# First gate projection at the last head's end, memory value groups kept apart, absorbed queries copied by ACT, output in chunk sweeps scaled on leaving PSUM

## The chip, the cores and the metric

The kernel runs on the 8 cores of one Trainium2 chip as one program; the cores do not talk to each other. Each core computes 1024 of the 8192 rows of the output (every eighth block of 128 rows). The metric is the device time of the slowest core in microseconds (us).

## The reference, cut to what matters

One decoder layer on a residual stream x of 8192 x 2048. Three mixers run side by side on h = RMSNorm(x); the change touches the parts around the attention's end, the memory branch and the output:

```
h   = rmsnorm(x, g_pre)
y_b = latent_attention(...) * silu(h @ W_zB)          # 16 heads, causal; gate z_B
kv  = rmsnorm(mem, mem_norm_g) @ w_mem_kv             # 256 memory tokens -> keys, values
s   = q_m . k_m * 512**-0.5 ; p = softmax(s)          # 4 memory heads of 512
y_m = (p @ v_m) * silu(h @ W_zM)
p_n = y_n @ w_branch[n] ; gates = sigmoid(h @ w_gate + b_gate)
out = sum_n(gates_n * p_n) @ w_out
y   = x + rmsnorm(out, g_post)
```

The kernel never forms q_m: it multiplies W_qM with the memory keys ("absorbed" queries), which gives a 2048 x 256 matrix per memory head, and multiplies h with that.

## The kernel before, in words

**Scheduling.** `Sched` takes operations in program order for five queues (pe, act, dve, pool, sp). Each engine runs its own list strictly in that order, and a semaphore wait is put before an operation wherever it reads or overwrites what another engine touches. So the order of the `sc.add` calls is the order of the work, and a wait holds up everything behind it on the same engine. Weights come in pieces of 128 x 2048 by DMAs that POOL issues (`load_piece`, L323) into a ring of buffers (`WStream`); `next()` issues the pieces for which the ring has room. PSUM is eight banks of 128 x 512 float32. `next_pair` deals out the pairs 0-1, 2-3, 4-5 in turn, `single` the banks 6 and 7 in turn.

**Stages on each core.** 0 to about 420 us: latents of all rows. To about 1696: 16 attention heads. Then 16 gate projections z_B with the memory keys mixed in (`proj`, `mem_k`), the memory values and eight gates z_M (`mem_v`, `gate_m`), the memory attention (`absorb_units`, `mem_scores`, `mem_sums`, `mem_values`), the gMLP branch, the merge of the three branches from about 2440, and from 3115 the output projection with the norm and the residual.

**Last head's end.** A head's third pass has 15 steps: scores (L786, L792), exp on ACT (L804), a `min` with the mask on DVE in the last three (L813), and the product with the values (L828) one step behind. In head 15 the eight tiles of h's second half are loaded by SP from the start of that pass and scaled by DVE (`scale_stg`, L915) in steps 5 to 12, each ahead of that step's `min`. After the last step `emit_final` divides on DVE (L838, L840), PE transposes (L850) and DVE copies (L853). Then DVE squares the memory tokens (`msq`, L1043, 128 x 4096) and PE starts z_B's first projection (L312, 32 matmuls of 512 columns), behind which the column sums `mm_ssm` (L1056) read `msq`.

**Memory stage.** `mem_v(c)` accumulates four pieces into banks 6 and 7; after every fourth, DVE copies both banks out (L1093). The order is mem_v(2c), gate_m(c), mem_v(2c+1). `absorb_units` makes eight units of 8 matmuls of 128 x 256 (L1114) into alternating single banks, copied out scaled by ACT (L1120) and DVE (L1122) in turn. `mem_scores` (L1141) waits for all eight copies. `mem_sums` sums the exponentials (L1155) and takes reciprocals on DVE (L1160), with two units between any two of them; `mem_values` (L1175) makes four products, each followed on DVE by two multiplications (L1179 out of PSUM, L1180).

**Output.** For each 128-row block j and each group of 512 columns 16 matmuls accumulate (`out_mm`, L1407), all of which wait for all 16 tiles of the merged activations `mg`. Groups 0 and 1 run over all j and are copied to SBUF by DVE (L1419) and squared by ACT (L1421). Then groups 2 and 3 run per j: squares (L1429), sum, root and reciprocal (L1433 to L1436), and for each half row a multiplication by the reciprocal and g_post (L1440), the addition of x (L1443) and a store.

Of the kernel before, what the change touches and what calls it, by code (L numbers as in the profile page):

```python
# [24 lines left out]
PC = {}  # L25
# [232 lines left out]
def build():  # L258
# [400 lines left out]
    place("rt1", 143, 2)  # L659
    maskb = v3(161, 8, 128)  # L660
# [256 lines left out]

    MSC = float(512.0 ** -0.5)
# [5 lines left out]
    for i in range(8):  # L924
        pl_z += [PC["memv"] + 2 * i, PC["zm"] + i, PC["memv"] + 2 * i + 1]
# [28 lines left out]

    def mixed(hd, wh, wr):
# [10 lines left out]
    for g, s in enumerate(all_steps):  # L966
# [24 lines left out]
        if 1 <= hd < 9:  # L991
            if i == 0:
                load_stg(hd - 1)
            if i == n_ab:
                scale_stg(hd - 1)
# [20 lines left out]
    def next_pair():  # L1016
        return 2 * rot("pp", 3)

    def single():
        return 6 + rot("sg", 2)  # L1020

    def proj(ws, act3, act_regs, parts=(range(16),)):
        w, wr = ws.next()
        w3 = w.rearrange("p (k c) -> p k c", k=16)
        b = next_pair()
        for ks in parts:
            sc.add("pe", lambda h, ks=ks: mm32(b, w3, act3, h, ks), reads=(wr,) + tuple(act_regs[ks.start:ks.stop]), writes=pregs(b))
        return b
# [15 lines left out]
    for c in range(16):  # L1044
        b = proj(wsz, hT, HT, (range(8), range(8, 12), range(12, 16)) if c == 0 else (range(16),))
# [50 lines left out]
    for c in range(8):  # L1096
        mem_v(2 * c)
        gate_m(c)
        mem_v(2 * c + 1)
    wsq = wsz  # L1100

    def absorb_units(hm):
        pcs = [wsq.next(q) for q in range(4)]
        units = []
        for q in range(8):
            def unit(q=q):
# [12 lines left out]
                if q % 2:  # L1119
# [12 lines left out]
    def mem_scores(hm):  # L1132
        A_, pm_ = Ah[hm % 2], pms[hm % 2]
        for mb in range(2):
            b = next_pair()

            def mm_sm(h, mb=mb, b=b):
                ins = None
                for k in range(16):
# [4 lines left out]
            sc.add("pe", mm_sm, reads=tuple(("Ah", hm % 2, q) for q in range(8)) + HT, writes=pregs(b))  # L1144
# [19 lines left out]
    def mem_values(hm):  # L1164
        pm_ = pms[hm % 2]
        for dc in range(4):
            c = hm * 4 + dc
            b = next_pair()
# [211 lines left out]
    NY = 4  # L1380
# [34 lines left out]
    for grp in range(2):  # L1415
        for j in range(8):
            bank = (grp * 8 + j) % 8
            out_mm(j, grp, bank)
            sc.add("dve", lambda h, j=j, grp=grp, bank=bank: h.tensor_copy(out=obuf[:, j, grp * 512:(grp + 1) * 512], in_=ps[:, bank, :]),  # L1419
                   reads=pregs(bank, 1), writes=(("obuf", j, grp),))  # L1420
            sc.add("act", lambda h, j=j, grp=grp: h.activation(out=junk[:, 0:512], in_=obuf[:, j, grp * 512:(grp + 1) * 512], func=AF.Square,  # L1421
                                                             accum_out=oss[:, 4 * j + grp:4 * j + grp + 1]),
                   reads=(("obuf", j, grp),), writes=("junk", "oss"))
    for j in range(8):
        b = 2 * (j % 4)
        pj = j % NY
        for half in range(2):
            out_mm(j, 2 + half, b + half)
            sc.add("act", lambda h, j=j, half=half, b=b: h.activation(out=junk[:, 0:512], in_=ps[:, b + half, :], func=AF.Square,  # L1429
                                                                    accum_out=oss[:, 4 * j + 2 + half:4 * j + 3 + half]),  # L1430
                   reads=pregs(b + half, 1), writes=("junk", "oss"))
        c8, c10 = 64 + j, 80 + j
        sc.add("dve", lambda h, j=j, c8=c8: h.reduce_sum(out=stat[:, c8:c8 + 1], in_=oss[:, 4 * j:4 * j + 4], axis=AX.X), reads=("oss",), writes=(("o8", j),))  # L1433
        sc.add("act", lambda h, c8=c8: h.activation(out=stat[:, c8:c8 + 1], in_=stat[:, c8:c8 + 1], func=AF.Sqrt, bias=EPS, scale=1.0 / D),
               reads=(("o8", j),), writes=(("o8", j),))
        sc.add("dve", lambda h, c8=c8, c10=c10: h.reciprocal(out=stat[:, c10:c10 + 1], in_=stat[:, c8:c8 + 1]), reads=(("o8", j),), writes=(("o10", j),))  # L1436
        for hf in range(2):
            hs = slice(hf * 1024, hf * 1024 + 1024)
            src = obuf[:, j, :] if hf == 0 else pair(b)
            sc.add("dve", lambda h, src=src, hs=hs, pj=pj, c10=c10: h.scalar_tensor_tensor(out=yo[pj][:, hs], in0=src, scalar=stat[:, c10:c10 + 1], in1=gpb[:, hs],  # L1440
                                                                                   op0=ALU.mult, op1=ALU.mult),
                   reads=(("obuf", j, 0), ("obuf", j, 1), ("o10", j), "gpb") + (pregs(b) if hf else ()), writes=(("yo", pj, hf),))
            sc.add("dve", lambda h, hs=hs, pj=pj: h.tensor_tensor(out=yo[pj][:, hs], in0=yo[pj][:, hs], in1=xob[pj][:, hs], op=ALU.add),  # L1443
                   reads=(("yo", pj, hf), ("xob", pj)), writes=(("yo", pj, hf),))
# [26 lines left out]
```

How the kernel before makes its waits and increments, by code:

```python
        def run(e, h):  # L224
            for op in by_eng[e]:
                for s, v in op.waits:
                    h.wait_ge(sems[s], v)
                if op.dma:
                    op.fn(h, sems["dma:" + op.key])
                else:
                    ins = op.fn(h)
                    if op.needed:
                        ins.then_inc(sems["eng:" + e], 1)
            if e == "sp":
                for s, v in final_waits:
                    h.wait_ge(sems[s], v)
# [21 lines left out]
def build():  # L258
# [63 lines left out]
        def fn(h, sem, idx=idx, dst_ap=dst_ap):  # L322
            h.dma_start(out=dst_ap, in_=wts[idx]).then_inc(sem, 16)
# [60 lines left out]
        place(nm, 177 + i, 1)  # L384
    cqn = v3(181, 4, 1024)
    place("cqn", 181, 8)
    CQN = ("cqn",)
    Tq = v2(197, 1024, F32)
    place("Tq0", 197, 4)
    place("Tq1", 197, 4)
    rstd_o = v2(201, 1024, F32)
    place("rstd_o", 201, 4)
    sc.dma("sp", lambda h, sem: h.dma_start(out=small[:], in_=small_d[:, :]).then_inc(sem, 16), "small", 1, writes=("small",))
    posi = stat[:, 128:192].bitcast(I32)
    sc.dma("sp", lambda h, sem: h.dma_start(out=posi, in_=pos_tm[:, :]).then_inc(sem, 16), "posi", 1, writes=("posi",))
    sc.add("dve", lambda h: h.memset(ones[:], 1.0), writes=("ones",))
# [7 lines left out]
            def fn(h, sem, q=q):  # L405
                h.dma_start(out=v2(114 + 16 * b + 16 // parts * q, 512 * per), in_=xaT[n][:, q * per * 512:(q + 1) * per * 512]).then_inc(sem, 16)
```

## Time and profile before

| | us |
|---|---|
| median of the 3 runs shown | 3503.81 |
| lowest and highest of them | 3240.55, 3646.15 |
| profiled execution, time | 3240.4 |
| its span, slowest core | 3238.5 |
| its span, fastest core | 3231.2 |
| PE busy, slowest core | 3136.9 |

The span runs from the first to the last instruction of the slowest core. The profiled execution's time is 1.9 us longer than its span. The rows further down all come from that execution. PE is TensorE, DVE VectorE, ACT ScalarE, POOL GpSimd, SP the queue that issues the other DMAs; a line number such as L312 is that of the kernel before.

### The profile page before, as it was taken

The page shows a single profiled execution, that of the slowest core. Times are in us where ns is not written, and L with a number is a line of the kernel's source. Part 1 is how long each engine was busy: PE and PEld are TensorE (multiplying, and loading weights), DVE is VectorE, ACT ScalarE, POOL GpSimd, SP SyncE. Part 2 cuts the span into 40 slices and gives each one's busy share as a digit, 9 for nine tenths or more (in the row PEclk, how much of TensorE's full clock was granted, in tenths as well). Part 3 has the DMA queues.
Part 4 walks back from the last instruction along what each step waited for, and adds up shares of the span by engine and source line. Part 5 has one row for each costly group of instructions (what it writes and reads, how often), then busy time and mean ns, then how long its engine had stood idle before and what let it go on. Part 6 is the DMA issues. An engine that isn't in the chain of part 4 may idle for free.

```text
span 3238.5 us, 61861 instructions; the slowest of 8 cores (3231.2 to 3238.5 us)
## 1 busy us (share of the span) xinstructions
PE 3136.9 (97%) x25408; PEld 1926.5 (59%) x25408; DVE 1181.8 (36%) x2246; ACT 1020.9 (32%) x1211; POOL 154.0 (5%) x292
## 2 busy tenths in 40 slices
PE   5999999999999999999999998999999999999998
PEld 3555577777777777777775444444444444444443
DVE  5444454444444444444451004326143111111115
ACT  3565444444444444444442111111110000000012
POOL 1000000000000000000001110000000000000010
PEclk8999999999999999999999999999999999999999
DMA  9555300000000000000047785245443444444485
GB/s 164 97 99 89 66 8 15 15 15 15 15 15 8 8 8 8 8 8 8 16 102 119 130 135 87 46 85 98 74 81 67 76 75 78 78 75 76 78 169 156
DMA packets 49811, 208.08 MB, mean 64 GB/s; under 512 B 5888, under 2 KB 6016, under 8 KB 46336
## 3 DMA queue, kind: packets, MB, share of 16 engines
q0 software_dynamic: 41472, 174.15, 32.0%
q1 hardware_dynamic: 8064, 29.99, 3.3%
q8 instruction: 207, 3.39, 0.4%
q14 instruction: 68, 0.56, 0.1%
HBM read 369.85 MB, written 8.39 MB: 117 GB/s over the span
## 4 chain that ended last, share of the span: by engine, by line
PE 91%; DVE 3%; DMA 3%; issue 1%; ACT 1%; POOL 0%; DVEq 0%; SPq 0%; ACTq 0%; POOLq 0%
PE ps L312 24%; PE ps L1355 10%; PE ps L828 8%; PE ps L786 8%; PE ps L792 8%; PE ps L762 7%; PE ps L742 7%; PE ps L517 4%; PE ps L1407 3%; PE ps L1232 3%; DMA AR<-xaT 2%; PE ps L1141 2%; PE ps L713 1%; PE ps L1087 1%; PE ps L1038 1%
## 5 line engine op out<-in xcount | busy, mean ns | idle before, releaser
L804 ACT ACTIVATE AR<-ps 128x768 bf16<-128x768 f32 (+1 forms) x656 | 603.6, 920 | 668.7 <-PE ps L792 595.8
L312 PE MATMUL ps<-AR 128*128 128x512 bf16 x3584 | 788.3, 380 | 1.8 <-DVE AR L1179 1.8
L312 PEld LDWEIGHTS ps<-AR 128*128 128x128 bf16 x3584 | 350.2, 98 | 421.7 <-issue 5.0
L828 PE MATMUL ps<-AR 128*128 128x129 bf16 x4608 | 373.2, 221 | 8.2 <-DVE AR L767 5.2
L786 PE MATMUL ps<-AR 128*128 128x256 bf16 (+2 forms) x2176 | 358.6, 279 | 1.8 <-DVE AR L728 0.9
L792 PE MATMUL ps<-AR 128*128 128x256 bf16 (+2 forms) x2176 | 358.4, 279 | 0.0
L828 PEld LDWEIGHTS ps<-AR 128*128 128x128 bf16 x4608 | 303.5, 98 | 73.7 <-issue 10.5
L1355 PE MATMUL ps<-AR 128*128 128x512 bf16 x1536 | 340.9, 380 | 0.0
L517 PE MATMUL ps<-AR 128*128 128x512 bf16 x1024 | 268.1, 391 | 35.1 <-DMA AR<-xaT 35.1
L762 PE MATMUL ps<-AR 128*128 128x128 bf16 x4096 | 289.8, 220 | 4.6 <-DVE AR L585 3.7
L762 PEld LDWEIGHTS ps<-AR 128*128 128x128 bf16 x4096 | 259.9, 98 | 56.9 <-issue 6.9
L742 PE MATMUL ps<-AR 128*128 128x512 bf16 x1024 | 284.0, 380 | 1.9 <-DVE AR L746 1.9
L746 DVE CAST AR<-ps 128x512 bf16<-128x512 f32 x256 | 176.7, 690 | 254.0 <-PE ps L742 254.0
L1355 PEld LDWEIGHTS ps<-AR 128*128 128x128 bf16 x1536 | 150.8, 98 | 181.8 <-issue 2.1
L323 POOL DMA_DIRECT2D AR<-wts x256 | 135.7, 532 | 2567.9 <-PE ps L828 1266.9
L767 DVE CAST AR<-ps 128x512 bf16<-128x512 f32 x256 | 177.5, 693 | 219.2 <-PE ps L762 213.2
L1336 ACT ACTIVATE AR<-ps,smallc 128x1024 f32<-128x1024 f32 x48 | 53.5, 1114 | 604.4 <-PE ps L312 604.4
L792 PEld LDWEIGHTS ps<-AR 128*128 128x128 bf16 x2176 | 198.8, 98 | 54.6
L518 PE MATMUL ps<-AR 128*128 128x64 bf16 x1024 | 200.6, 196 | 0.0
L517 PEld LDWEIGHTS ps<-AR 128*128 128x128 bf16 x1024 | 102.7, 100 | 161.3 <-issue 49.9
L786 PEld LDWEIGHTS ps<-AR 128*128 128x128 bf16 x2176 | 173.5, 98 | 9.4 <-issue 2.7
L1361 DVE TENSOR_TENSOR AR<-ps,AR 128x1024 f32<-128x1024 f32 x32 | 39.2, 1225 | 375.3 <-PE ps L1355 375.3
(158 smaller groups left out, 2317.6 us busy)
## 6 DMA issues: line engine op xcount, KB each, us to landing
AR<-wts POOLq DMA_DIRECT2D x256, 512.0 KB, 5.1
AR<-xaT POOLq DMA_DIRECT2D x14, 2048.0 KB, 15.5
AR<-xoT SPq DMA_DIRECT2D x16, 512.0 KB, 4.8
AR<-xo SPq DMA_DIRECT2D x8, 1024.0 KB, 10.7
y<-AR SPq DMA_DIRECT2D x16, 512.0 KB, 6.7
AR<-xaT POOLq DMA_DIRECT2D x8, 512.0 KB, 29.8
AR<-rows SPq DMA_DIRECT2D x12, 256.0 KB, 5.7
AR<-wcA POOLq DMA_DIRECT2D x4, 576.0 KB, 16.9
```

What stands on the lines that cost most here:

```text
L312: ins = h.matmul(ps[:, out_pair_b + half, :], w3[:, k, :], act3(k)[:, half * 512:(half + 1) * 512], start=(k == 0), stop=(k == 15))
L517: h.matmul(ps[:, bank, :], xs, wca[:, k, 0:512], start=(k == 0), stop=(k == 15))
L518: ins = h.matmul(ps[:, kr, b * 64:(b + 1) * 64], xs, wca[:, k, 512:576], start=(k == 0 and (u >= NQ or b == 0)), stop=(k == 15), skip_grou ...
L742: ins = h.matmul(ps[:, b, :], wh[:, k, 256:384], ckvn[:, k, t * 512:(t + 1) * 512], start=(k == 0), stop=(k == 3))
L746: sc.add("dve", lambda h: h.tensor_copy(out=kT[:, t * 512:(t + 1) * 512], in_=ps[:, b, :]), reads=pregs(b, 1), writes=(("kT", t),))
L762: ins = h.matmul(ps[:, b, bi * 128:(bi + 1) * 128], ckvn[:, k, blk * 128:(blk + 1) * 128], wh[:, k, 384:512], start=(k == 0), stop=(k == 3))
L767: sc.add("dve", lambda h: h.tensor_copy(out=vaug[:, t * 4:(t + 1) * 4, 0:128], in_=ps[:, b, :].rearrange("p (a b) -> p a b", a=4)), reads= ...
L786: h.matmul(ps[:, sb + r, i * n:(i + 1) * n], kT[:, kb * 128:(kb + 1) * 128], q_[:, c0:c1], start=(i == 0), stop=False, skip_group_check=True)
L792: ins = h.matmul(ps[:, sb + r, i * n:(i + 1) * n], kpe2[:, kb * 128:(kb + 1) * 128], r_[:, c0:c1], start=False, stop=True, skip_group_chec ...
L804: sc.add("act", lambda h: h.activation(out=pT[pt][:, :, 0:w], in_=ps[:, sb:sb + 2, 0:w], func=AF.Exp), reads=pregs(sb), writes=(("pT", pt),))
L828: ins = h.matmul(ps[:, ob, o:o + 129], pT[pt][:, r, i * n + (j - s["jl"]) * 128:i * n + (j - s["jl"] + 1) * 128], vaug[:, kb, :], start=(k ...
L1355: ins = h.matmul(ps[:, b2 + half, :], w3[:, k, :], yfn(k)[:, half * 512:(half + 1) * 512], start=(k == 0), stop=(k == 15))
```

## The change: what it does

1. **Last head's end.** In the last step, ahead of that step's own product with the values, PE does the first half (k 0 to 7) of z_B's first projection, into banks 4 and 5; the second half follows that product, and the final transposes come after it. The stage's loop then starts with `mm_ssm` on PE. `msq` keeps its place behind the last copy L853 on DVE.
2. **Memory values.** The order becomes mem_v(2c), mem_v(2c+1), gate_m(c), and the list of weight pieces with it.
3. **Absorbed queries.** ACT makes all eight copies of a memory head. `mem_scores` is split in two operations, k 0 to 11 (which waits for six copies) and k 12 to 15. The fourth product of `mem_values` goes to banks 6 and 7 instead of the next pair. With 1. this shifts which pair later calls get.
4. **Output.** Group 0 is done in two sweeps over all eight j, k 0 to 11 and then k 12 to 15, each waiting only for its own tiles and pieces. All groups are squared by ACT out of PSUM and then multiplied by g_post by DVE out of PSUM. The last part multiplies by the reciprocal and adds x in one operation per half row.

`NEARLY` is 8, so the loads and scalings of h keep their order; `rt0` is placed and not used.

```diff
-        pl_z += [PC["memv"] + 2 * i, PC["zm"] + i, PC["memv"] + 2 * i + 1]
+        pl_z += [PC["memv"] + 2 * i, PC["memv"] + 2 * i + 1, PC["zm"] + i]
...
+    def proj(ws, act3, act_regs, parts=(range(16),), b=None, later=None):
+        w, wr = ws.next(0 if later is None else 3)
+        w3 = w.rearrange("p (k c) -> p k c", k=16)
+        b = next_pair() if b is None else b
+        for ks in parts:
+            if later is not None and ks.start > 0:
+                later.append(lambda ks=ks: sc.add("pe", lambda h: mm32(b, w3, act3, h, ks), reads=(wr,) + tuple(act_regs[ks.start:ks.stop]), writes=pregs(b)))
+                continue
+            sc.add("pe", lambda h, ks=ks: mm32(b, w3, act3, h, ks), reads=(wr,) + tuple(act_regs[ks.start:ks.stop]), writes=pregs(b))
+        return b
...
         for s in ([all_steps[g - 1]] if g else []) + ([s] if g + 1 == len(all_steps) else []):
+            if g + 1 == len(all_steps) and s is all_steps[g]:
+                rest_z = []
+                zb0 = proj(wsz, hT, HT, (range(8), range(8, 12), range(12, 16)), 4, rest_z)
             ob = emit_pv(s)
             if s["last"]:
                 pend[g + 2] = emit_final(s, ob)
+    for un in rest_z:
+        un()
     for g in sorted(pend):
         pend[g]()
...
-        b = proj(wsz, hT, HT, (range(8), range(8, 12), range(12, 16)) if c == 0 else (range(16),))
+        b = zb0 if c == 0 else proj(wsz, hT, HT)
...
     for c in range(8):
         mem_v(2 * c)
+        mem_v(2 * c + 1)
         gate_m(c)
-        mem_v(2 * c + 1)
...
-                if q % 2:
+                if True:
                     sc.add("act", lambda h: h.activation(out=dst, in_=ps[:, bank, :], func=AF.Copy, scale=MSC), reads=pregs(bank, 1), writes=(("Ah", hm % 2, q),))
...
+            for k0 in (0, 12):
+                ks = range(k0, 12 if k0 == 0 else 16)
+                sc.add("pe", lambda h, f=mm_sm, ks=ks: f(h, ks), reads=tuple(("Ah", hm % 2, q) for q in range(ks.start // 2, ks.stop // 2)) + HT, writes=pregs(b))
...
-            b = next_pair()
+            b = next_pair() if dc < 3 else 6
...
+    def out_part(j, grp, bank, ks):
+        def mm(h):
+            ins = None
+            for k in ks:
+                ins = h.matmul(ps[:, bank, :], mg(k)[:, j * 128:(j + 1) * 128], wop[grp * 4 + k // 4][0].rearrange("p (k c) -> p k c", k=4)[:, k % 4, :],
+                               start=(k == 0), stop=(k == 15))
+            return ins
+        sc.add("pe", mm, reads=tuple(("mg", k) for k in ks) + tuple({wop[grp * 4 + k // 4][1]: None for k in ks}), writes=pregs(bank, 1))
+
+    def out_sq(j, grp, bank):
+        sc.add("act", lambda h: h.activation(out=junk[:, 0:512], in_=ps[:, bank, :], func=AF.Square, accum_out=oss[:, 4 * j + grp:4 * j + grp + 1]),
+               reads=pregs(bank, 1), writes=pregs(bank, 1) + ("junk", "oss"))
+
+    def out_mul(j, grp, bank):
+        cs = slice(grp * 512, (grp + 1) * 512)
+        dst, reg = (obuf[:, j, cs], ("obuf", j, grp)) if grp < 2 else (yo[j % NY][:, cs], ("yo", j % NY, 1))
+        sc.add("dve", lambda h: h.tensor_tensor(out=dst, in0=ps[:, bank, :], in1=gpb[:, cs], op=ALU.mult), reads=pregs(bank, 1) + ("gpb",), writes=(reg,))
+
+    for ks in (range(12), range(12, 16)):
         for j in range(8):
-            bank = (grp * 8 + j) % 8
-            out_mm(j, grp, bank)
...
+            out_part(j, 0, j, ks)
+            if ks.start:
+                out_sq(j, 0, j)
+                out_mul(j, 0, j)
+    for j in range(8):
+        out_mm(j, 1, j)
+        out_sq(j, 1, j)
+        out_mul(j, 1, j)
     for j in range(8):
...
             out_mm(j, 2 + half, b + half)
+            out_sq(j, 2 + half, b + half)
+            if half == 0:
+                out_mul(j, 2, b)
         c8, c10 = 64 + j, 80 + j
         sc.add("dve", lambda h, j=j, c8=c8: h.reduce_sum(out=stat[:, c8:c8 + 1], in_=oss[:, 4 * j:4 * j + 4], axis=AX.X), reads=("oss",), writes=(("o8", j),))
+        out_mul(j, 3, b + 1)
...
-            src = obuf[:, j, :] if hf == 0 else pair(b)
-            sc.add("dve", lambda h, src=src, hs=hs, pj=pj, c10=c10: h.scalar_tensor_tensor(out=yo[pj][:, hs], in0=src, scalar=stat[:, c10:c10 + 1], in1=gpb[:, hs],
-                                                                                   op0=ALU.mult, op1=ALU.mult),
...
-            sc.add("dve", lambda h, hs=hs, pj=pj: h.tensor_tensor(out=yo[pj][:, hs], in0=yo[pj][:, hs], in1=xob[pj][:, hs], op=ALU.add),
...
+            src = obuf[:, j, :] if hf == 0 else yo[pj][:, hs]
+            sc.add("dve", lambda h, src=src, hs=hs, pj=pj, c10=c10: h.scalar_tensor_tensor(out=yo[pj][:, hs], in0=src, scalar=stat[:, c10:c10 + 1], in1=xob[pj][:, hs],
+                                                                                   op0=ALU.mult, op1=ALU.add),
```

## Rows read from the trace of the kernel before

**Rows 1.** Page, part 1: busy time of each engine over the span.

```profile
PE 3136.9 (97%) x25408; PEld 1926.5 (59%) x25408; DVE 1181.8 (36%) x2246; ACT 1020.9 (32%) x1211; POOL 154.0 (5%) x292
```

**Rows 2.** What PE waited for, whole span: us in total, times, longest.

```profile
PE ps L1114 <- DVE AR L1122: 5.5, 4, 4.1
PE ps L1087 <- DVE AR L1093: 5.4, 3, 1.8
...
PE ps L1407 <- DVE AR L1365: 3.5, 1, 3.5
...
PE ps L1155 <- DVE AR L1179: 2.7, 3, 0.9
PE ps L312 <- DVE AR L1179: 1.8, 2, 0.9
...
PE ps L1114 <- DVE AR L1093: 1.8, 1, 1.8
...
PE ps L1232 <- DVE AR L1179: 0.9, 1, 0.9
...
PE ps L1141 <- ACT AR L1120: 1.1, 1, 1.1
```

**Rows 3.** Timeline, last head's end: start, us, engine, line, idle before and releaser.

```profile
1688.62 2.48 DVE L915 SCALAR_TENSOR_TENSOR AR<-AR,smallc 128x1024 bf16<-128x1024 f32 x2 [6.26 <-DMA AR<-xoT]
...
1691.85 2.49 PE L828 MATMUL ps<-AR 128*128 128x129 bf16 x24 [2.95 <-DVE AR L813]
...
1695.67 0.37 PE L850 MATMUL ps<-identb,AR 128*128 128x128 bf16 x2 [1.34 <-DVE AR L840]
...
1696.36 2.28 DVE L1043 TENSOR_TENSOR AR<-AR 128x4096 bf16<-128x4096 bf16 x1
...
1704.51 1.91 PE L1056 MATMUL ps<-AR,ones 128*128 128x256 bf16 x16
```

**Rows 4.** Windows: stretch, us, busy of PE, PEld, DVE, ACT, POOL, clock, DMA, GB/s.

```profile
1692.50:1699.30 6.80, 5.46 (x27) 2.76 (x28) 3.92 (x7) 0.00 (x0) 1.59 (x3) 0.50 0.73 112
1857.00:1864.00 7.00, 5.26 (x25) 2.28 (x24) 1.38 (x2) 1.02 (x1) 1.59 (x3) 1.00 0.77 129
...
1992.90:1999.70 6.80, 5.84 (x28) 4.08 (x29) 5.28 (x6) 0.60 (x1) 0.00 (x0) 0.50 0.01 2
...
3115.80:3119.20 3.40, 3.40 (x10) 1.24 (x9) 0.00 (x0) 0.00 (x0) 2.20 (x5) 0.51 1.05 322
...
60.00:75.00 15.00, 0.43 (x2) 0.19 (x3) 11.25 (x31) 1.52 (x4) 0.00 (x0) 0.53 1.02 168
```

**Rows 5.** The chain that ended last: start, us, instructions of one line.

```profile
1706.41 27.63 PE ps L312 x128
...
3115.12 112.37 PE ps L1407 x512
```

**Rows 6.** Busy time by stretch: the memory value projections.

```profile
1846.00:1930.00 84.00, 76.84 (x361) 34.96 (x360) 5.91 (x9) 8.19 (x8) 12.19 (x23) 1.00 0.85 138
```

**Rows 7.** Timeline, memory attention, heads 0 and 1.

```profile
1930.49 0.60 ACT L1120 ACTIVATE AR<-ps 128x512 bf16<-128x512 f32 x1 [4.42 <-PE ps L1114]
...
1982.49 3.62 PE L1175 MATMUL ps<-AR 128*128 128x512 bf16 x16
...
1987.56 1.22 DVE L1179 TENSOR_TENSOR AR<-ps,AR 128x1024 bf16<-128x1024 f32 x1
...
1987.85 1.91 PE L1114 MATMUL ps<-AR 128*128 128x256 bf16 x16
...
1989.49 1.22 DVE L1179 TENSOR_TENSOR AR<-ps,AR 128x1024 bf16<-128x1024 f32 x1
...
1993.86 8.43 PE L1114 MATMUL ps<-AR 128*128 128x256 bf16 x48 [4.10 <-DVE AR L1122]
```

**Rows 8.** Timeline, the end of the last row block.

```profile
3228.97 0.16 DVE L1436 RECIPROCAL stat<-stat 128x1 f32<-128x1 f32 x1 [0.40 <-ACT stat L1434]
...
3233.28 1.23 DVE L1443 TENSOR_TENSOR AR<-AR 128x1024 f32<-128x1024 f32 x1
```

More of the change, by code:

```diff
@@ L659, in build @@
     place("rt1", 143, 2)
+    rt0 = v2(179, 512, F32)
+    place("rt0", 179, 2)
     maskb = v3(161, 8, 128)
@@ L916, in scale_stg @@
                                                      in1=rstd_o, op0=ALU.mult, op1=ALU.mult), reads=(("stg", i), "rstd_o", "small"), writes=(("hT", k),))
+    NEARLY = 8
     MSC = float(512.0 ** -0.5)
@@ L953, in build, with next_pair, single @@
         place(("ym", k), 32 + 2 * k, 2)
+    def next_pair():
+        return 2 * rot("pp", 3)
+    def single():
+        return 6 + rot("sg", 2)
+    def proj(ws, act3, act_regs, parts=(range(16),), b=None, later=None):
[8 more added lines that the diff above has]
+        return b
     def mixed(hd, wh, wr):
@@ L981, in build @@
             if i == n_ab:
-                for k in range(8, 16):
+                for k in range(NEARLY, 16):
                     load_stg(k)
-                wsz.prefetch(6)
+                wsz.prefetch(NEARLY - 2)
                 sc.dma("pool", lambda h, sem: h.dma_start(out=v2(189, 4096), in_=memT[:, :]).then_inc(sem, 16), "memn", 1, writes=("memn",))
-            if i >= n_ab + 5 and i - n_ab - 5 < 8:
-                scale_stg(8 + i - n_ab - 5)
+            if i >= n_ab + 5 and i - n_ab - 5 < 16 - NEARLY:
+                scale_stg(NEARLY + i - n_ab - 5)
         if hd == 0 and i >= 4 and i < 12:
@@ L990, in build @@
             sc.add("dve", lambda h, sl=sl: h.reciprocal(out=rstd_o[:, sl], in_=rstd_o[:, sl]), reads=("rstd_o",), writes=("rstd_o",))
-        if 1 <= hd < 9:
+        if 1 <= hd < 1 + NEARLY:
             if i == 0:
@@ L1011, in build @@
                 pend[g + 2] = emit_final(s, ob)
+    for un in rest_z:
+        un()
     for g in sorted(pend):
         pend[g]()
[L1016 to L1024, printed above, removed]
-        b = next_pair()
-        for ks in parts:
-            sc.add("pe", lambda h, ks=ks: mm32(b, w3, act3, h, ks), reads=(wr,) + tuple(act_regs[ks.start:ks.stop]), writes=pregs(b))
-        return b
     def mem_k(c):
@@ L1135, in mem_scores, with mm_sm @@
             b = next_pair()
-            def mm_sm(h, mb=mb, b=b):
+            def mm_sm(h, ks, mb=mb, b=b):
                 ins = None
-                for k in range(16):
+                for k in ks:
                     for half in range(2):
@@ L1143, in mm_sm @@
                 return ins
-            sc.add("pe", mm_sm, reads=tuple(("Ah", hm % 2, q) for q in range(8)) + HT, writes=pregs(b))
+            for k0 in (0, 12):
+                ks = range(k0, 12 if k0 == 0 else 16)
+                sc.add("pe", lambda h, f=mm_sm, ks=ks: f(h, ks), reads=tuple(("Ah", hm % 2, q) for q in range(ks.start // 2, ks.stop // 2)) + HT, writes=pregs(b))
             sc.add("act", lambda h, mb=mb, b=b: h.activation(out=pm_[:, mb, :], in_=pair(b), func=AF.Exp), reads=pregs(b), writes=(("pm", hm % 2, mb),))
@@ L1167, in mem_values @@
             c = hm * 4 + dc
-            b = next_pair()
+            b = next_pair() if dc < 3 else 6
             t_ = tmpb[dc % 2]
@@ L1414, in build @@
         load_xob(j)
-    for grp in range(2):
-        for j in range(8):
-            bank = (grp * 8 + j) % 8
-            out_mm(j, grp, bank)
[L1419 to L1423, printed above, removed]
+    def out_part(j, grp, bank, ks):
+        def mm(h):
+            ins = None
+            for k in ks:
+                ins = h.matmul(ps[:, bank, :], mg(k)[:, j * 128:(j + 1) * 128], wop[grp * 4 + k // 4][0].rearrange("p (k c) -> p k c", k=4)[:, k % 4, :],
[10 more added lines that the diff above has]
+    for ks in (range(12), range(12, 16)):
+        for j in range(8):
+            out_part(j, 0, j, ks)
[6 more added lines that the diff above has]
+        out_mul(j, 1, j)
     for j in range(8):
```

6 lines of the change are left out of this document (1 added, 5 removed).

## The prediction

> **What bounds the kernel now.** First the page's busy times: PE is busy for 3136.9 us of a span of 3238.5 us, 97%, and no other engine for more than 59% [rows 1]. So only two things can move the time: PE's stops, and stretches in which PE runs at half clock. The change adds and removes no matmul. All that PE stood still is 3238.5 - 3136.9 = 101.6 us, 3.1%; a gain of more than 2% (65 us) would need two thirds of it, and the places that the change touches hold far less.
>
> Second, the list of what PE waited for [rows 2]. Seven of its rows lie in code that the change touches: 5.5 us for copies of absorbed queries by DVE, 5.4 and 1.8 us for copies of the memory values, 3.5 us for the last merged tile before the output, 2.7, 1.8 and 0.9 us for the multiplications after the memory products, and 1.1 us for a copy by ACT. They sum to 22.7 us.
>
> Third, the timeline at the last head's end [rows 3]. The reader is to see which product with the values waits. PE stops for 2.95 us and then does 24 matmuls of L828, three steps in one. So it waits at the first of the last three steps: its mask operation stands on DVE behind two scalings of h (L915) that started only at 1688.62, after 6.26 us for their load. A second stop of 1.34 us lies ahead of the transposes.
>
> Fourth, the granted clock after stops [rows 4]. It is 1.00 (2.4 GHz) nearly everywhere. After the stop of 2.95 us it is 0.50 (1.2 GHz) for 6.8 us, after one of 4.10 us [rows 7] for 6.8 us, after one of 3.5 us for 3.4 us; around a stop of 7.00 - 5.26 = 1.74 us it stays at 1.00. So three of these four stops cost more than themselves: half of the busy time of the slow stretch behind them comes on top.
>
> **The change part by part.** Full-speed prices: a 512-column matmul takes 27.63 / 128 = 0.216 us [rows 5], so a half projection of 16 takes 3.5 us; two absorb units take 1.91 us, one 0.96 [rows 7].
>
> *Last head's end.* The first half projection is put ahead of the last step's product only. The stop of 2.95 us belongs to a product two steps earlier and stays. From 1691.85 to the end of the column sums L1056 (1704.51 + 1.91 = 1706.42) PE now takes 14.57 us: 1.34 of stop, 5.46 busy us at half clock, which cost 2.7 [rows 4], and so 10.5 us of work at full speed. After the change the 1.34 us go, since the division on DVE lies beside 3.5 us of projection. But the column sums now follow the transposes at once, and their input `msq` is still made behind the last copy on DVE: from the transposes' end (1695.67 + 0.37 = 1696.04) to the end of `msq` (1696.36 + 2.28 = 1698.64) it is 2.6 us [rows 3], with the restart 2.7. Until now the whole projection (6.9 us) hid this; now nothing does, and all later projections stand behind it on PE. A stop of 2.7 us is nearest to the one of 2.95, which drew a slow stretch. With one short stretch (3.4 us, cost 1.7) after each of the two stops: 10.5 + 1.7 + 2.7 + 1.7 = 16.6, a **loss of 2.0 us**. Ends: no slow stretch at all 13.2 (gain 1.4), a long one (6.8 us, cost 3.4) at both 20.0 (loss 5.4). The Trainium skill (TensorE: Matmul & The Clock Gate, the part on oscillation) says that a kernel pays anew for the return to full clock at every long pause between bursts of matmuls. The three slow stretches after late stops [rows 4] agree, and by that rule the new stop costs more than its length, so that this part loses. On POOL, the pieces for the buffers that masks and transposes hold are issued about 7 us later; the ring has six pieces ahead of them, of which four gate projections alone are 28 us of PE work, so that costs nothing. SP's list is the same.
>
> *Memory values.* A group's two copies by DVE now lie beside a gate projection of 6.9 us, and bank 6 is needed only after it. The 5.4 and 1.8 us go: **gain 7.2 us**. The cover would be gone only if weights came late: DMA is busy to 0.85 here [rows 6], and the 84 us get 8% shorter, to about 0.92, below the 1.05 that it showed elsewhere [rows 4]. The gate's silu on ACT (about 1 us) is ahead of the first absorbed copy; that is at most 0.1 us.
>
> *Absorbed queries.* ACT takes 0.60 us per copy [rows 7] against 0.96 us of PE per unit, so ACT keeps up with two banks. The wait of 1.1 us goes with the split, and of the 5.5 us those 1.4 that lie in head 0 (5.5 less the longest, 4.1) go, because copies no longer stand behind reciprocals on DVE: **gain 2.5 us**. In head 1 it is a trade. Now, from the products' start (1982.49) to the end of the units (1993.86 + 8.43 = 2002.29) it is 19.8 us [rows 7]. After: products and sums need 16 + 4 matmuls, 4.3 us; then the first unit wants a bank of 6 and 7, which the fourth product has just got, and that is free when DVE has finished its multiplication, 1989.49 + 1.22 = 1990.71, at +8.2. So PE stops for about 4 us in another place; 8 units take 7.7 us; the slow stretch after the stop costs what it costs now, 8.43 - 6 x 0.96 = 2.7. Sum 8.2 + 0.1 + 7.7 + 2.7 = 18.7, **gain 1.1 us** (ends: 0.4 with 3.4 of clock cost, 3.8 with none). In heads 1 and 2 the sums and the first gate after the products each waited 0.9 us for DVE; with pairs dealt out one fewer per head the sums find theirs free and the gate waits about 0.15: 1.8 + 1.8 - 0.3, **gain 3.3 us**.
>
> *Start of the gMLP branch.* Counting the calls of `next_pair`, the last memory head's products had pairs 2-0-1-2; they get 1-2-0 and banks 6-7. The next stage begins in bank 0, now that of the third product instead of the second. The third multiplication ends 1987.56 + 1.22 - 1982.49 = 6.3 us after the products' start [rows 7], PE is there after 3.5: a stop of 2.9 us in place of 0.9 [rows 2]. With a short slow stretch, as the nearest row (2.95) shows: 2.9 + 1.7 - 0.9, **loss 3.7 us** (ends 2.0 without and 5.4 with a long one).
>
> *Output.* The first sweep needs tiles 0 to 11 and runs 96 x 0.216 = 20.7 us before it wants the others, so the 3.5 us go [rows 2], and with them the slow stretch: 512 matmuls took 112.37 us against 110.5 at 0.216 [rows 5], 1.9 us. **Gain 5.4 us.** In the second sweep a bank comes every 0.86 us, while ACT needs about 0.8 and DVE about 0.65 per bank (half of L1443's 1.23 [rows 8]); bank 0 is wanted again only 6.9 us later, so PE does not wait. At the very end, from the reciprocal's end (3228.97 + 0.16 = 3229.13) to the last addition's (3234.51) it is 5.4 us [rows 8]; now one multiplication of 0.65 goes ahead of the reciprocal, of which some 0.5 is not hidden by the root, and two operations of about 1.3 plus 0.2 follow: 3.3. **Gain 2.1 us**; the last store moves with it.
>
> **Sum.** +2.0 - 7.2 - 2.5 - 1.1 - 3.3 + 3.7 - 5.4 - 2.1 = -15.9 us, against the profiled execution's 3240.4: **3224.5 us**, 0.5% less. That execution stands with the lowest of the three runs shown (3240.55); their median, 3503.81, lies 8% above it, and the forecast is for runs like the profiled one. With all uncertain terms at their good ends (-1.4, -3.8, +2.0) the sum is -23.7, at their bad ends (+5.4, -0.4, +5.4) it is -10.1: 3216.7 to 3230.3.
>
> **The rivals.**
> 1. *The new stops draw no slow clock.* For: the stop of 1.74 us drew none. Against: at 2.7 and 2.9 us they lie close to that of 2.95, which did [rows 4]. Then +0.3 and +2.0 for those two terms, sum -19.3: 3221 us. Chance 0.20.
> 2. *The early half projection does cover the stop of 2.95 us*, so that this part does what it seems to say. For it: only if the wait belonged to the last step. The 24 matmuls after the stop speak against [rows 3]. It would save 2.95 + 1.7 more: 3220 us. Chance 0.06.
> 3. *Weights come late.* The stops that go (memory values 7.2, output 3.5) are time in which DMA caught up, and PE waits for pieces instead. For: DMA at 0.85 [rows 6]. Against: no wait of PE for weights stands in the list. 3224.5 + 10.7 = 3235 us. Chance 0.08.
> 4. *Slower than before, by the clock.* Four stops of 2.7 to 4 us lie between the last head and the gMLP branch. Without any clock cost the sum is -23.7; if each draws more than 23.7 / 4 = 5.9 us of cost, 11.9 us at half clock, the change loses. For: in the opening, after a long stop, the clock was 0.53 over 15 us [rows 4], 14 us at half; at 7 us each the time is 3240.4 - 23.7 + 28 = 3245 us. Against: late stretches were 3.4 or 6.8 us. Chance 0.04. By the page of the Trainium skill named above (TensorE: Matmul & The Clock Gate, the part on oscillation) such a cost follows each long pause, which is this rival's mechanism.
>
> **How the numbers follow.** The forecast has 0.60, the rivals 0.38; 0.02 is for what is not seen here. A measurement of this kernel tells about 2% (65 us) from no change; none of the cases reaches it. So within 2% 0.97, faster 0.01, slower 0.02. The range takes in the forecast's ends, rivals 1 to 3 and a few us of scatter between executions: 3213 to 3238.
>
> **What would show each step.** After: the wait of L828 for the mask stays near 3 us; a new wait of the column sums for `msq` of 2.7 us; no wait of `mem_v` for its copies; about 4 us before the first unit in head 1, released by the multiplication; about 2.9 us before the first matmul of the gMLP branch; no wait at the output's start and clock 1.00 there; 2 us less between the last matmul and the end. It would be wrong if PE waits for a DMA in the memory stage, or if the time stays above 3238 us.

## The result, and the profile after

The changed kernel takes **3221.04 us** (median of the runs shown; the profiled execution is the one with that time), and the ratio of its undisturbed runs to those of the kernel before is **0.994, 95% interval 0.9926 to 0.9955**: 0.6% faster, 15 to 24 us of 3240. The forecast was 3224.5 us in a range of 3213 to 3238, faster by 15.9 us. Between the two profiled executions (3240.4 and 3221.04) the change is 19.4 us. Executions that a lower clock on a whole die made over 1% longer are left out of all ratios and of the medians below, which is why the medians quoted for the kernel before (3503.81, later 3453.53) lie so far above 3240; smaller disturbances, up to some 45 us, stay in and widen the ratios of the experiments.

The page's busy times after, which answer to [rows 1]. They cannot be set against each other for PE: the matmuls are the same, but 407 of their 25408 records are missing here. The span fell by 19.2 us, from 3238.5 to 3219.3.

```profile
PE 3116.9 (97%) x25001; PEld 1929.2 (60%) x25408; DVE 1162.3 (36%) x2230; ACT 1028.9 (32%) x1227; POOL 153.3 (5%) x292
```

What PE waited for after, line, releaser, us in total, times, longest; the opening and rows that did not change are left out. L830 is the old L828, L1125 the old L1114, L1245 the old L1232, L1067 the old L1056:

```profile
PE ps L1125 <- DVE AR L1192: 3.9, 1, 3.9
...
PE ps L1245 <- DVE AR L1192: 2.8, 1, 2.8
...
PE ps L1067 <- DVE AR L1054: 2.7, 1, 2.7
PE ps L830 <- DVE AR L815: 2.7, 1, 2.7
```

Seven rows of [rows 2] are gone: the copies of absorbed queries, the copies of memory values (twice), the last tile before the output, the sums, the first gate and the ACT copy. Four stops stand in the code that the change touches. The 2.7 us of the column sums for `msq` (L1054) are new. The 2.8 us at the start of the gMLP branch were 0.9 before. The 3.9 us ahead of the units, now for the fourth product's multiplication, stand in place of the 4.1 for a copy. The 2.7 us for the mask stayed.

The timeline at the last head's end, to be set beside [rows 3], shows the stop for the mask, which stays, and the new one for `msq`: start, us, engine, line, idle before.

```profile
1689.38 3.76 DVE L917 SCALAR_TENSOR_TENSOR AR<-AR,smallc 128x1024 bf16<-128x1024 f32 x3 [6.43 <-DMA AR<-xoT]
...
1693.89 1.89 PE L830 MATMUL ps<-AR 128*128 128x129 bf16 x16 [2.74 <-DVE AR L815]
...
1696.00 3.73 PE L312 MATMUL ps<-AR 128*128 128x512 bf16 x15 [0.22 <-issue]
...
1699.56 0.64 PE L830 MATMUL ps<-AR 128*128 128x129 bf16 x8
...
1703.49 0.28 PE L852 MATMUL ps<-identb,AR 128*128 128x128 bf16 x2
...
1704.08 2.28 DVE L1054 TENSOR_TENSOR AR<-AR 128x4096 bf16<-128x4096 bf16 x1
...
1706.50 3.24 PE L1067 MATMUL ps<-AR,ones 128*128 128x256 bf16 x16 [2.74 <-DVE AR L1054]
```

PE still stops for the mask, which stands on DVE behind scalings of h (three here; L917, after 6.43 us for their load). The half projection (L312, 15 of its 16 matmuls recorded) stands ahead of the last product only, so it covers nothing of that stop. The transposes end at 1703.77, the copy follows, `msq` runs to 1706.36, and PE stands from 1703.77 to 1706.50.

The value stage after, as a stretch of the same columns as [rows 6], and the first memory head's products with what follows them [rows 7]:

```profile
1841.60:1924.50 82.90, 82.48 (x379) 37.64 (x385) 6.22 (x9) 8.18 (x8) 12.67 (x24) 1.00 0.87 151
```

```profile
1975.44 3.62 PE L1188 MATMUL ps<-AR 128*128 128x512 bf16 x16
...
1982.44 1.22 DVE L1192 TENSOR_TENSOR AR<-ps,AR 128x1024 bf16<-128x1024 f32 x1
...
1983.81 9.12 PE L1125 MATMUL ps<-AR 128*128 128x256 bf16 x64 [3.89 <-DVE AR L1192]
...
1992.98 2.32 PE L1152 MATMUL ps<-AR 128*128 128x512 bf16 x10
```

From the first mem_v to the first absorbed unit it is now 82.9 us in place of 90.9, with PE busy to 82.48 of 82.90. From head 0's products (1975.44) to the next scores (1992.98) it is 17.5 us in place of 19.6: PE stops while DVE works through four multiplications, the last ending at 1982.44 + 1.22 = 1983.66, and then runs all eight units in one piece.

At the output no stop stands ahead of the first sweep's matmuls (L1433), where [rows 2] had 3.5 us, and at the end one operation per half row follows the reciprocal in place of two [rows 8]: from 3213.30 to 3216.03 it is 2.7 us in place of 5.4.

```profile
3100.83 27.79 PE L1433 MATMUL ps<-AR 128*128 128x512 bf16 x125
```

```profile
3213.15 0.15 DVE L1470 RECIPROCAL stat<-stat 128x1 f32<-128x1 f32 x1
3213.55 2.48 DVE L1474 SCALAR_TENSOR_TENSOR AR<-AR,stat 128x1024 f32<-128x1024 f32 x2 [0.24 <-DVE stat L1470]
```

### The profile page after: what moved, and what is told of

It reads as the page before. It is cut to its first block, busy times and chain, and to the rows that moved or that the text cites. A ratio compares the mean times of both kernels' runs of the same rounds, so it can differ in the third digit from the quotient of the medians.

```text
span 3219.3 us, 61465 instructions; the slowest of 8 cores (3212.6 to 3219.3 us)
## 1 busy us (share of the span) xinstructions
PE 3116.9 (97%) x25001; PEld 1929.2 (60%) x25408; DVE 1162.3 (36%) x2230; ACT 1028.9 (32%) x1227; POOL 153.3 (5%) x292
## 4 chain that ended last, share of the span: by engine, by line
PE 90%; DVE 4%; issue 3%; ACT 2%; DMA 2%; POOL 0%; DVEq 0%; SPq 0%; ACTq 0%; POOLq 0%
PE ps L312 24%; PE ps L1368 10%; PE ps L830 8%; PE ps L788 7%; PE ps L794 7%; PE ps L764 7%; PE ps L744 7%; PE ps L1245 3%; PE ps L517 3%; PE ps L1420 3%; PE ps L1152 2%; PE ps L715 1%; DMA AR<-xaT 1%; PE ps L1125 1%; PE ps L1049 1%
## 5 line engine op out<-in xcount | busy, mean ns | idle before, releaser
L312 PE MATMUL ps<-AR 128*128 128x512 bf16 x3502 | 780.7, 379 | 4.7 <-issue 0.4
L312 PEld LDWEIGHTS ps<-AR 128*128 128x128 bf16 x3584 | 350.4, 98 | 418.8 <-issue 2.2
L830 PE MATMUL ps<-AR 128*128 128x129 bf16 x4608 | 373.4, 221 | 7.9 <-DVE AR L769 5.2
L830 PEld LDWEIGHTS ps<-AR 128*128 128x128 bf16 x4608 | 303.7, 98 | 73.4 <-issue 10.3
L1368 PE MATMUL ps<-AR 128*128 128x512 bf16 x1506 | 340.0, 381 | 1.7 <-issue 0.2
L517 PE MATMUL ps<-AR 128*128 128x512 bf16 x964 | 262.4, 397 | 19.1 <-DVE AR L439 13.5
L744 PE MATMUL ps<-AR 128*128 128x512 bf16 x879 | 252.8, 380 | 9.7 <-DVE AR L748 1.9
```

The lines of the kernel that those rows point to most:

```text
L312: ins = h.matmul(ps[:, out_pair_b + half, :], w3[:, k, :], act3(k)[:, half * 512:(half + 1) * 512], start=(k == 0), stop=(k == 15))
L517: h.matmul(ps[:, bank, :], xs, wca[:, k, 0:512], start=(k == 0), stop=(k == 15))
L744: ins = h.matmul(ps[:, b, :], wh[:, k, 256:384], ckvn[:, k, t * 512:(t + 1) * 512], start=(k == 0), stop=(k == 3))
L830: ins = h.matmul(ps[:, ob, o:o + 129], pT[pt][:, r, i * n + (j - s["jl"]) * 128:i * n + (j - s["jl"] + 1) * 128], vaug[:, kb, :], start=(k ...
L1368: ins = h.matmul(ps[:, b2 + half, :], w3[:, k, :], yfn(k)[:, half * 512:(half + 1) * 512], start=(k == 0), stop=(k == 15))
```

## The experiments

Each kernel is the one before or the changed one with one edit. The part ahead of the last scores, which no edit touches, ends at times that differ by up to 9 us between cores and executions, and the slowest core sets the time. So the stages are compared beside the times, as means over the eight cores of each profiled execution. The kernel before ran beside each group as well: its median was 3240.0 us beside the changed kernel, 3241.0 beside the four parts and 3241.7 beside e1 to e4, and beside the later ones it scattered from 3238 to 3284. Times of different groups are not comparable to better than 1 or 2 us. A stage runs between the starts of the first and last weight loads of its lines (the records of loads are complete): the head's end from the last scores matmul to the last column sum; values from the first mem_v to the first unit; attention from there to the last memory product; start from there to the first matmul of the gMLP branch; gMLP's first 512 matmuls; output from the last branch matmul to the last output matmul; tail from there to the end.

```
us, mean of cores      head's end  values  attention  start  gMLP  output  tail | time, median
before                       15.8    90.9      171.7    1.4 110.5   115.0  11.1 | 3240.4 (profiled)
changed                      17.3    82.9      163.8    3.4 110.5   110.5   8.5 | 3221.0
p1_head   part 1 alone       17.3    90.9      171.8    3.4 111.7   114.9  10.6 | 3245.2
p2_values part 2 alone       15.7    82.9      171.6    1.4 110.5   115.4  10.8 | 3234.4
p3_absorb part 3 alone       16.4    90.9      164.1    1.4 110.3   114.0  11.0 | 3233.3
p4_output part 4 alone       16.5    90.9      171.6    1.4 110.5   110.5   8.5 | 3233.9
a2_again  changed, again     17.7    82.9      163.7    3.4 110.3   110.5   8.4 | 3222.4
e1_msq                       14.7    82.9      163.9    3.4 111.1   110.5   8.5 | 3221.1
e2_cover                     10.3    82.9      163.9    3.4 111.2   110.5   8.3 | 3216.6
e3_pairs                     17.6    82.9      164.0    0.2 110.3   110.5   8.3 | 3219.5
e4_head0                     18.4    82.9      159.1    3.4 110.7   110.5   8.4 | 3218.4
e5_all                       10.2    82.9      159.1    0.2 110.3   110.5   8.7 | 3206.1
e5_more                      10.1    82.9      159.1    0.2 110.3   110.5   8.2 | 3204.9
c1_msq2                      20.3    82.9      163.9    3.4 110.7   110.5   8.5 | 3225.4
```

**Parts one at a time.** Theory: the time is PE's stops and slow stretches, and each part moves those of its own stage. The first kernel has only the half projection ahead of the last product:

```diff
+            if g + 1 == len(all_steps) and s is all_steps[g]:
+                rest_z = []
+                zb0 = proj(wsz, hT, HT, (range(8), range(8, 12), range(12, 16)), 4, rest_z)
             ob = emit_pv(s)
...
+    for un in rest_z:
+        un()
...
```

> The kernel before with part 1 of the change alone (first gate projection at the last head's end). Theory (stops of PE): the stop for the mask stays, the 1.34 us ahead of the transposes go, and a new stop of 2.7 us for msq comes, part of the cores with a slow stretch behind it: 1 to 3 us slower than the kernel before. Rival (the early half projection covers the stop for the mask): the mask stop of L815 is gone on the slowest core and the time is 2 to 5 us lower.

Ratio 0.9981 (0.995 to 1.0013); the medians are 3245.2 us against 3241.0, 4.2 us more. Its waits, on its slowest core (L828 is the product with the values, L1240 the gMLP branch, L1064 the column sums):

```profile
PE ps L828 <- DVE AR L813: 3.8, 1, 3.8
...
PE ps L1240 <- DVE AR L1187: 2.8, 1, 2.8
PE ps L1064 <- DVE AR L1051: 2.7, 1, 2.7
```

The rival is out: the mask stop is there, 3.8 us on this core and 0.9 or more on every other. The loss is larger than the 1 to 3 us expected, because the stop at the gMLP branch came with this part as well: the projection that now has banks 4 and 5 for itself draws no pair, so every later call gets the pair before. All eight cores ran the branch's first matmuls more slowly (111.5 to 111.8 us against 110.5 before).

The second has the two mem_v together:

```diff
-        pl_z += [PC["memv"] + 2 * i, PC["zm"] + i, PC["memv"] + 2 * i + 1]
+        pl_z += [PC["memv"] + 2 * i, PC["memv"] + 2 * i + 1, PC["zm"] + i]
...
         mem_v(2 * c)
+        mem_v(2 * c + 1)
         gate_m(c)
-        mem_v(2 * c + 1)
```

> The kernel before with part 2 alone (memory value groups kept apart). Theory: the 5.4 and 1.8 us of waits for the copies of banks 6 and 7 go, nothing takes their place: 7 to 8 us lower. Rival (weights come late once the pauses are gone): PE waits for DMA in this stage, and the time is 0 to 3 us lower.

Ratio 0.998 (0.9946 to 1.0015); the value stage is 82.9 us in place of 90.9, 8.0 less, on all eight cores, and no wait for a DMA or for L1093 is left in it. The medians differ by 6.6 us, a little less than the 7 to 8 expected. Weights are not late; the rival is out.

The third has the copies by ACT, the split scores and banks 6 and 7 for the fourth product:

```diff
-                if q % 2:
+                if True:
...
-            b = next_pair()
+            b = next_pair() if dc < 3 else 6
...
```

> The kernel before with part 3 alone (all absorbed queries copied by ACT, scores split, fourth memory product in banks 6 and 7). Theory: 1.1, 1.4, 2.3 and 3.9 us go as in the stages of the changed kernel, and the gMLP branch starts with a stop of about 0.9 us, because without part 1 the pairs are dealt out so that bank 0 belongs to the second product: 8 to 9 us lower. Rival (the stop of 2.8 us at the gMLP branch comes from banks 6 and 7 alone): it shows here as well, and the time is 5 to 7 us lower.

Ratio 0.9981 (0.9949 to 1.0012). The attention stage is 164.1 us in place of 171.7, and the medians differ by 7.7 us, just short of the 8 to 9 expected. Its waits on core 2 (L1114 the units, L1234 the gMLP branch):

```profile
PE ps L1114 <- DVE AR L1181: 3.9, 1, 3.9
...
PE ps L1234 <- DVE AR L1181: 0.9, 1, 0.9
```

The stop ahead of the units in head 1 is 3.9 us, as in the changed kernel, so it belongs to this part; the gMLP branch starts after 0.9 us, so the 2.8 us there need part 1's shift. The rival is out.

The fourth has the output stage alone (out_part, out_sq, out_mul as in the diff).

> The kernel before with part 4 alone (output in two sweeps, squares and g_post out of PSUM). Theory: the stop of 3.5 us for the last tile and the slow stretch behind it go, 5.4 us, and the tail behind the last matmul gets 2 to 3.2 us shorter: 7 to 9 us lower. Rival (DVE or ACT hold up the banks of the second sweep): PE waits in the output stage, and the time is under 5 us lower.

Ratio 0.9981 (0.9952 to 1.001). Output and tail are 110.5 + 8.5 = 119.0 us in place of 126.1, 7.1 less, as are the medians, with no wait of PE in the stage. Each of these four intervals holds 1, so none can be told from no change by its ratio alone; the stages can.

**The stops that came, one at a time.** First `msq` ahead of the last step's products:

```diff
+            if g + 1 == len(all_steps) and s is all_steps[g]:
+                sc.add("dve", lambda h: h.tensor_tensor(out=msq, in0=memn, in1=memn, op=ALU.mult), reads=("memn",), writes=("msq",))
                 rest_z = []
...
-    sc.add("dve", lambda h: h.tensor_tensor(out=msq, in0=memn, in1=memn, op=ALU.mult), reads=("memn",), writes=("msq",))
```

> The changed kernel with msq made on DVE ahead of the last step's products instead of behind the last copy. Theory (the stop of the column sums is a cover that the change took away): the stop of 2.7 us is gone, and on cores that had a slow stretch behind it that too: 2.5 to 4.5 us less than the changed kernel, about 3217 us. Rival (msq only moves the queue, the division waits behind it): a stop of about 2 us appears at the transposes, and the time stays within 1 us of the changed kernel.

```profile
1695.77 2.28 DVE L1030 TENSOR_TENSOR AR<-AR 128x4096 bf16<-128x4096 bf16 x1
...
1705.39 0.28 PE L852 MATMUL ps<-identb,AR 128*128 128x128 bf16 x2
...
1705.50 1.91 PE L1067 MATMUL ps<-AR,ones 128*128 128x256 bf16 x16
```

`msq` now runs beside the half projection, and the column sums start 0.11 us after the transposes do, with no stop. The head's end is 2.6 us shorter in the mean. But the time is 3221.1, ratio 0.9945 (0.9916 to 0.9973): not less. In the profiled execution the opening ended 1.8 us later in the median of the cores, the mask stop was up to 4.2 us, and the gMLP branch's first matmuls were slow on six cores in place of two. So the stage answers the question, and the expected 3217 us were a miss.

Then the half projection one step earlier as well:

```diff
+        if g + 2 == len(all_steps):
+            rest_z = []
+            zb0 = proj(wsz, hT, HT, (range(8), range(8, 12), range(12, 16)), 4, rest_z)
```

> As the kernel before this one in the list, and the first half projection one step earlier, ahead of the product that waits for the first mask. Theory: the stop for the mask (1 to 4 us, by core) is covered by 3.5 us of projection and no slow stretch follows: the slowest core gets another 2 to 4 us shorter, about 3214 us. Rival (DMA of h sets the end of the head whatever PE does): the stop appears at a later place, at the second half of the projection, and nothing is gained.

```profile
1690.86 3.76 DVE L917 SCALAR_TENSOR_TENSOR AR<-AR,smallc 128x1024 bf16<-128x1024 f32 x3 [2.46 <-DMA AR<-xoT]
...
1693.38 3.40 PE L312 MATMUL ps<-AR 128*128 128x512 bf16 x15
...
1696.61 1.56 PE L830 MATMUL ps<-AR 128*128 128x129 bf16 x24
```

PE takes the half projection at 1693.38, while DVE still scales h until 1694.62, and the last 24 matmuls with the values follow without a stop. The head's end falls from 14.7 to 10.3 us, close to the 10.5 us of pure work that the prediction worked out for nearly the same stretch, and the time to 3216.6, ratio 0.9909 (0.9877 to 0.9941). That is 4.5 us less than e1, but not the 3214 expected, which counted on 3217 for e1. The scaling of h no longer sets PE's end.

Third, two pairs skipped, so that the gMLP branch begins in the first product's bank:

```diff
+    next_pair()
+    next_pair()
     for c in range(8):
         mem_v(2 * c)
```

> The changed kernel with two pairs skipped in the dealing ahead of the memory value stage, so that the gMLP branch's first bank belongs to the first memory product again. Theory: the stop of 2.8 us at the gMLP branch is gone and nothing else changes: 2.8 us less than the changed kernel, more on the cores that had a slow stretch there. Rival (the next banks are late as well): the stop is split over the following banks and less than 1 us is gained.

The start takes 0.2 us in place of 3.4 and the first matmuls 110.3. Of the memory branch only these waits are left (L1067 the column sums, L1127 the units in head 1):

```profile
PE ps L1127 <- DVE AR L1194: 3.9, 1, 3.9
...
PE ps L1067 <- DVE AR L1054: 2.7, 1, 2.7
```

No later bank stops PE in place of the first. Two lines of bookkeeping were worth 3.2 us of the stage. The time, 3219.5 us, ratio 0.9918 (0.9887 to 0.9948), is only 1.5 less than the changed kernel's, not the 2.8 expected: in this execution the last scores ended 2.3 us later in the mean.

Fourth, head 0's last product back in a pair (with the same two skipped calls, so that all later pairs are those of the changed kernel):

```diff
-            b = next_pair() if dc < 3 else 6
+            b = next_pair() if dc < 3 or hm == 0 else 6
...
```

> The changed kernel with the fourth product of memory head 0 in the next pair as before, and two pairs skipped so that all later calls get the pairs that they have in the changed kernel. Theory: the stop of 3.9 us ahead of head 1's absorbed units is gone with its slow stretch, a wait of 0.9 us of the sums comes back: 3 to 5 us less than the changed kernel. Rival (the copies wait for something else on that stretch): the units stop elsewhere in it, and under 1 us is gained.

```profile
PE ps L1247 <- DVE AR L1194: 2.8, 1, 2.8
...
PE ps L1067 <- DVE AR L1054: 2.7, 1, 2.7
PE ps L1170 <- DVE AR L1194: 0.9, 1, 0.9
```

The 3.9 us are gone, the sums' 0.9 us are back, and the attention stage is 159.1 us in place of 163.8. The time is 3218.4 us, ratio 0.9921 (0.9886 to 0.9956), 2.6 less than the changed kernel's where 3 to 5 were expected; the head's end was 1.1 us longer in this execution. Banks 6 and 7 were wanted by the absorbed units right behind that product; only in heads without units behind them is the move free.

**What a stop costs beside its length.** `msq` twice, nothing else:

```diff
     sc.add("dve", lambda h: h.tensor_tensor(out=msq, in0=memn, in1=memn, op=ALU.mult), reads=("memn",), writes=("msq",))
+    sc.add("dve", lambda h: h.tensor_tensor(out=msq, in0=memn, in1=memn, op=ALU.mult), reads=("memn",), writes=("msq",))
```

> The changed kernel with msq computed twice, which lengthens the stop of the column sums from 2.7 to 5.0 us and changes nothing else. Theory (a longer stop costs itself and draws the slow stretch on more cores): the stop is 5.0 us on all cores, a slow stretch follows on all 8, and the head's end takes 2.3 us plus 1 to 2 us more. Rival (a stop costs its length only): 2.3 us more and the clock as in the changed kernel.

```profile
PE ps L1068 <- DVE AR L1055: 5.1, 1, 5.1
```

The stop is 5.1 us on all eight cores, and the eight us behind it ran at a mean clock of 0.66 to 0.80 on all of them; in the changed kernel, behind 2.7 us, six cores show 0.79 to 0.81 there and two 1.00. Two of these stretches, the first of the changed kernel's core 0 and the second of the longer stop's core 4 (start and end, us, busy us of PE, PEld, DVE, ACT and POOL, clock):

```profile
1706.50:1714.50 8.00, 7.95 (x45) 4.37 (x47) 4.17 (x7) 1.67 (x2) 0.00 (x0) 1.00 0.61 122
```

```profile
1707.90:1715.90 8.00, 7.76 (x33) 4.36 (x35) 2.81 (x4) 1.67 (x2) 0.00 (x0) 0.69 0.41 81
```

The head's end grew from 17.3 or 17.7 us to 20.3, by 2.6 to 3.0 us where the stop grew by 2.4. 3225.4 us against 3221 to 3222.4. The theory holds in kind, not in size: a longer stop drew the slow clock on more cores, but it cost 0.2 to 0.6 us beside its length and not the 1 to 2 expected. The rival, that the clock stays as it was, is out.

**All corrections together.** They are the three edits above (`msq`, the half projection, head 0's fourth product) and one skipped pair in place of two, since head 0 draws one more.

> The changed kernel once more, as a yardstick for the runs beside it. Theory: 3219 to 3222 us, with the stops of 2.7, 3.9 and 2.8 us on every core and the slow stretch behind each on some cores only.

> The changed kernel with all four corrections: msq ahead of the last products, the first half projection ahead of the product that waits for the first mask, head 0's fourth memory product in the next pair, and the dealing shifted by one pair so that the gMLP branch starts in the first product's bank. Theory (the four gains lie in different stages and add): 7 us at the head's end, 4.5 at head 1's units, 3.2 at the gMLP branch, of 3221: about 3206 us. Rival (stops move on to a later place): over 3212 us.

> The kernel with all four corrections again, in more rounds. Theory: 3205 to 3207 us, about 0.990 of the kernel before and 0.995 of the changed kernel. Rival (its first time was a lucky draw of the opening): 3210 us or more.

The yardstick gave 3222.4 us, a little above the 3219 to 3222 expected (ratio to the kernel before 0.9899, 0.9797 to 1.0001, so unclear by itself). The combined kernel gave 3206.1 us (ratio 0.985, 0.9749 to 0.9952), and in more executions 3204.9, ratio 0.987 (0.9823 to 0.9917). The kernel before scattered upwards beside them, so these ratios overstate the gain; 3204.9 against the profiled 3240.4 is 0.989. It is 35 us below the profiled execution of the kernel before and 16 below that of the changed kernel; the rivals are out. Its only waits of PE between the last head and the end are these (L1305 the spatial gating, which no edit touches, L1170 the sums in head 1):

```profile
PE ps L1305 <- DVE AR L1312: 4.4, 4, 1.5
...
PE ps L1170 <- DVE AR L1194: 0.9, 1, 0.9
```

## Why the prediction came out as it did

The direction, the mechanism and the places were right; the size was short by 3.5 us, 15.9 forecast against 19.4. The step that failed most is the price of the new stop at the start of the gMLP branch, 3.7 us forecast and 2.0 measured. Step by step, with the means over cores:

- *What bounds.* The same matmuls, another sum of stops: every stage above moved by its stops of PE and the clock behind them. (The list that the prediction calls seven rows has eight; their sum is right.)
- *Last head's end*, forecast loss 2.0 us: 1.5 (15.8 to 17.3; 1.9 in the second execution of the changed kernel). The new stop was 2.7 us on all eight cores, as worked out from the end of the transposes to the end of `msq`; the stop for the mask stayed, and it is not one figure but 0.6 to 4.6 us by core and execution.
- *Memory values*, forecast gain 7.2: 8.0. The prediction counted the listed waits, and the list counts each stop a little short. Two rows of the kernel before show it:

```profile
1879.41 1.89 PE L1087 MATMUL ps<-AR 128*128 128x512 bf16 x8
1883.11 1.89 PE L1087 MATMUL ps<-AR 128*128 128x512 bf16 x8 [1.81 <-DVE AR L1093]
```

From start to start it is 3.70 us, of which eight matmuls at 0.216 need 1.73: PE lost 1.97 us where the list has 1.81. A single matmul's record lasts 0.38 us (380 ns in the page's row of L312) though the next can start after 0.216, and the list counts from its end. At four stops that is 0.65 of the 0.8 us.
- *Absorbed queries*, forecast gain 2.5 + 1.1 + 3.3 = 6.9: 7.9 (171.7 - 163.8). In its three terms it is 2.9, 1.3 and 3.9, each a little more than forecast, as the waits that go were again counted short. On the slowest cores head 1 gained more, 2.1 us (19.6 to 17.5): PE's stop was 3.9 us in the forecast place, but the slow stretch behind it was 3.4 us long in place of the 6.8 us taken over from before. Four of the eight cores had a stretch of 3.4 us there before already.
- *Start of the gMLP branch*, forecast loss 3.7: **this is the step that failed in size.** It reads "With a short slow stretch, as the nearest row (2.95) shows". The stop was 2.8 us, as worked out, but the slow stretch, put at 1.7 us, came on two of eight cores (4 and 7: gMLP 111.6 us where the other six took 110.1) and not on the slowest, core 6; measured loss 2.0 (1.4 to 3.4, gMLP 110.5 in the mean as before). Core 6 and then core 4, in the columns of [rows 4], over the 8 us that begin at the stop's end:

```profile
2091.10:2099.10 8.00, 7.95 (x37) 3.64 (x39) 2.46 (x3) 0.00 (x0) 0.94 (x2) 1.00 0.57 85
```

```profile
2086.10:2094.10 8.00, 8.00 (x31) 3.30 (x32) 2.45 (x3) 0.00 (x0) 0.53 (x1) 0.80 0.62 97
```

The row chosen as nearest was one core's draw. That the clock was not the stop's certain companion stood in rival 1, at 0.20, and for this stop rival 1 was right on six cores, for the stop at the column sums it was wrong on six. So it is luck that the measured time is rival 1's 3221 us.
- *Output*, forecast gain 5.4 and 2.1: 4.5 and 2.6. The 5.4 are right for the core that they were read from. In the mean of the cores half had no slow stretch here before (the 512 matmuls took 110.1 or 111.8 us by core), so the mean gain at the start is less.

These steps sum to 19.5 us in the means. That the time fell by nearly the same 19.4 is partly luck: the slowest core is another one, and core 6 after the change had its last scores 2.3 us later than core 4 before it, in a part that no edit touches. Between these two cores the step at the gMLP branch is off by the most as well (a loss of 1.5 us in place of 3.7), closely followed by the absorbed queries (a gain of 9.0 in place of 6.9).

Rival 2 was wrong and the first kernel shows it; its idea, one step earlier, was worth 4.4 us of the head's end. Rival 3 was wrong: no wait for weights anywhere, at 151 GB/s in the value stage. Rival 4 was far off: in the changed kernel no slow stretch behind these stops was longer than 6.8 us, and the stop at the gMLP branch drew none or one of 3.4. The forecast that the change would stay within 2% held.

What stays open: why a stop of the same length draws a slow stretch on one core and not on the next. Of the 12 cores that had just had a stretch of 6.8 us behind the mask stop, 11 had none behind the 2.7 us of the column sums, of 28 others only 6; what lies behind that was not tested. The scatter of some us ahead of the last scores was not studied.

## What to carry to other kernels

When a piece of work is moved, list what it was hiding where it stood: here a projection had covered an operation on another engine, and its departure cost 2.7 us where its arrival saved 1.3. When an operation stops drawing from a rotating set of buffers, or takes a fixed one, write out which buffer each later stage begins with; a stop far behind the edit may come from that. A stop ahead of several products in order is removed at the first of them that waits. A slow stretch read behind one stop on one core is not its price: look at the same stop on all cores before it goes into a sum.

## What the runs showed of the hardware

The granted clock behind stops of nearly equal length differed from core to core in one execution: behind 2.7 us it fell to 1.2 GHz on six of eight cores, behind 2.8 us on two (on all eight in the kernel with part 1 alone), behind 5.1 us on eight. Over all profiled executions of this case, core by core: behind the 1.7 to 1.8 us at the memory values on 0 of 128 stops, behind the 2.7 us of the column sums on 23 of 40, behind the 2.8 us at the gMLP branch on 29 of 56, behind the 3.5 us ahead of the output on 14 of 32, behind the 3.9 to 4.1 us ahead of the units on 88 of 88. So length alone does not decide it. The Trainium skill (TensorE: Matmul & The Clock Gate, section on HAM oscillation) has every long pause followed by such a stretch; the runs agree for the stops of 3.9 us and more and show that shorter ones were followed by one on some cores and not on others.
